# A decoder layer with routed experts: routing lists moved to a late item, half-page weight loads, bias products ahead of the last page, and one more unused product

## The diff under test

- Selection lists (`more_selections`, `more_products`, VectorE's `further_blocks`) move from item 0 to item 30; what item 0 itself needs of them stays ahead of it (`first_blocks`). The scatter of item 0 moves from behind page 2 to behind page 1.
- Half pages: pages 2 and 3 of expert 1 and pages 3 and 5 of expert 31 are read as two halves of 1 MB with a semaphore for each; in item 0 TensorE signals each half of pages 0 and 1 as read.
- Bias order: the bias products stand ahead of page 3 instead of behind it. Banks 0 and 1 are released each after its own last product of page 3; the last multiplication of the activation is done in two halves.
- One unused product of 264 columns over the full array is added in front of the rank products, behind the first copy of the turned rows. It writes bank 0, which the first item overwrites.
- Three semaphores become steps of VectorE's shared one (shown here as the table of steps alone).

```diff
--- before.py
+++ after.py
@@ -354,7 +353,7 @@
         once_steps = {
             "pe_steps": ("ab_made", "cum_ready", "oss_turned", "kpe_ready", "kpe_turned", "qlat_ready", "ltok_ready", "os_ready", "shw_ready", "os_turned", "shl_ready", "logits", "cols", "lg_ready"),
             "act_steps": ("abT_copied", "qk_sig", "v_sig", "x32_ready", "krow_copied", "kpe_copied", "osr_copied", "os_copied", "shrow_copied"),
-            "dve_steps": ("upad_zero", "qk_silu", "v_silu", "cum_read", "on_root", "kpe_rot", "shw_biased", "lT_copied", "sdiag_ready", "rsc_ready", "v8_ready", "e1h_ready", "m1_ready", "items_ready"),
+            "dve_steps": ("upad_zero", "bg_done", "bgm_ready", "qk_silu", "l2_rs", "v_silu", "cum_read", "on_root", "kpe_rot", "shw_biased", "lT_copied", "sdiag_ready", "rsc_ready", "v8_ready", "e1h_ready", "m1_ready", "items_ready"),
             "pool_steps": ("x32_zero",),
         }
 
...
@@ -429,6 +428,10 @@
 
         moe_read = sem("moe_read")
         gu_ready = sem("gu_ready")
+        half_read = sem("half_read")
+        HALVED = {1: (2, 3), NE - 1: (3, 5)}
+        LISTS = NE - 2
+        half_in = [sem(f"half_in{i}") for i in range(2)]
         sel_new = sem("sel_new")
         selg_new = sem("selg_new")
         gathered = sem("gathered")
@@ -489,6 +492,14 @@
                     sp.dma_start(slots[s], src).then_inc(slot_in[s], 16)
 
 
+            def load_half(c, e, s, h, n):
+                r = slice(2048 * h, 2048 * (h + 1))
+                if c < 4:
+                    src = wgu[bass.ds(e, 1), :, CH * c + r.start:CH * c + r.stop].rearrange("a p n -> p (a n)")
+                else:
+                    src = wdn[bass.ds(e, 1), c - 4, :, r].rearrange("a p n -> p (a n)")
+                sp.dma_start(slots[s][:, r], src).then_inc(half_in[n] if h else slot_in[s], 16)
+
             for c in range(RING):
                 sp.wait_ge(*used[NCH - RING + c])
                 load(c, 0, c)
...
@@ -505,8 +516,14 @@
             sp.wait_ge(stage("h2_turned"), 6)
             load(1, 1, RING + 1)
             for c in range(2, 6):
-                sp.wait_ge(moe_read, c - 1)
-                load(c, 1, (6 + c) % SLOTS)
+                if c in HALVED[1]:
+                    sp.wait_ge(half_read, c - 1)
+                    load_half(c, 1, (6 + c) % SLOTS, 0, HALVED[1].index(c))
+                    sp.wait_ge(moe_read, c - 1)
+                    load_half(c, 1, (6 + c) % SLOTS, 1, HALVED[1].index(c))
+                else:
+                    sp.wait_ge(moe_read, c - 1)
+                    load(c, 1, (6 + c) % SLOTS)
             with sp.Fori(0, GROUPS) as g:
                 for r in range(GROUP):
                     for c in range(6):
...
@@ -515,7 +532,11 @@
             for j in range(NE - 2, NE):
                 for c in range(6):
                     sp.wait_ge(moe_read, 6 * j + c - SLOTS + 1)
-                    load(c, j, (6 * j + c) % SLOTS)
+                    if c in HALVED.get(j, ()):
+                        load_half(c, j, (6 * j + c) % SLOTS, 0, HALVED[j].index(c))
+                        load_half(c, j, (6 * j + c) % SLOTS, 1, HALVED[j].index(c))
+                    else:
+                        load(c, j, (6 * j + c) % SLOTS)
             K = number_of_items(sp)
             with sp.If(K > NE):
                 with sp.Fori(NE, NJ) as j:
...
@@ -563,12 +584,20 @@
             pe.wait_ge(gtok_copied, 1)
             turn_gathered(0, 4).then_inc(g_turned, 1)
             more_gates((1, 2)).then_inc(stage("route"), 1)
-            def item(at, homes, first=False):
+            def item(at, homes, first=False, halved={}, lists=False):
                 pe.wait_ge(hg_ready, at(1, 1))
                 for c in range(4):
                     s, landed = homes[c]
+                    if c == 3:
+                        pe.wait_ge(sel_new, at(1, 2))
+                        for x in range(4):
+                            u, y = x // 2, x % 2
+                            pe_mm(bank[u][SLOT * y:SLOT * (y + 1), :], lhsT=pick[NE * u:NE * (u + 1), :],
+                                  rhs=brow[NE * u:NE * (u + 1), HALF * y:HALF * (y + 1)], start=False, stop=False, skip_group_check=True)
                     pe.wait_ge(slot_in[s], landed)
                     for kk in range(2):
+                        if kk == 1 and c in halved:
+                            pe.wait_ge(*halved[c])
                         k = 2 * c + kk
                         weights_k = slots[s][:, 2048 * kk:2048 * (kk + 1)]
                         for x in range(4):
@@ -576,26 +605,25 @@
                             mm = pe_mm(bank[x // 2][SLOT * (x % 2):SLOT * (x % 2 + 1), :],
                                        lhsT=hg[:, k % 4, SLOT * (k // 4):SLOT * (k // 4 + 1)],
                                        rhs=weights_k[:, HALF * x:HALF * (x + 1)],
-                                       start=(k == 0), stop=False, skip_group_check=True)
+                                       start=(k == 0), stop=(k == 7), skip_group_check=True)
+                            if k == 7 and x == 1:
+                                mm.then_inc(gu_ready, 1)
+                        if kk == 0 and first and c < 2:
+                            mm.then_inc(half_read, 1)
                     mm.then_inc(moe_read, 1)
-                    if first and c == 0:
-                        more_selections()
-                    if first and c == 1:
-                        more_products()
-                    if c == (2 if first else 0):
+                    if c == (1 if first else 0):
                         if first:
                             pe.wait_ge(stage("rest_in"), 128)
-                            pe.wait_ge(stage("rg_copied"), 1)
+                            pe.wait_ge(stage("blocks"), 2)
                         scatter(at)
+                    if lists and c == 1:
+                        pe.wait_ge(acc_added, at(4, 5))
+                        more_selections()
+                    if lists and c == 2:
+                        more_products()
+                        pe.wait_ge(stage("rg_copied"), 1)
 
                 pe.wait_ge(acc_added, at(4, 5))
-                pe.wait_ge(sel_new, at(1, 2))
-                for x in range(4):
-                    u, y = x // 2, x % 2
-                    mm = pe_mm(bank[u][SLOT * y:SLOT * (y + 1), :], lhsT=pick[NE * u:NE * (u + 1), :],
-                               rhs=brow[NE * u:NE * (u + 1), HALF * y:HALF * (y + 1)], start=False, stop=True, skip_group_check=True)
-                    if y == 1:
-                        mm.then_inc(gu_ready, 1)
                 gather_tile(2, GROW, True)
                 gather_prompt()
 
@@ -606,8 +634,8 @@
                       rhs=ident[:, SROW], start=True, stop=True).then_inc(selT_turned, 1)
                 pe.wait_ge(gtok_copied, at(1, 2))
                 turn_gathered(0, 2)
-                pe.wait_ge(act_ready, at(1, 1))
                 for y in range(2):
+                    pe.wait_ge(act_ready, at(2, 1 + y))
                     for q in (2 * y, 2 * y + 1):
                         mm = pe.transpose(bank[4 - 2 * y][:, P * q:P * (q + 1)], act_[:, P * q:P * (q + 1)], ident)
                     mm.then_inc(a_turned, 1)
@@ -616,6 +644,8 @@
                     s, landed = homes[4 + m // 4]
                     if m % 4 == 0:
                         pe.wait_ge(slot_in[s], landed)
+                    if m % 4 == 2 and 4 + m // 4 in halved:
+                        pe.wait_ge(*halved[4 + m // 4])
                     if m == 0:
                         pe.wait_ge(actT_ready, at(2, 1))
                     if m == 2:
@@ -629,7 +659,8 @@
 
             def fixed(j):
                 n = range(6 * j, 6 * j + 6)
-                item(lambda m, a: m * j + a, [(i % SLOTS, moe_base[i % SLOTS] + 16 * (i // SLOTS + 1)) for i in n], j == 0)
+                item(lambda m, a: m * j + a, [(i % SLOTS, moe_base[i % SLOTS] + 16 * (i // SLOTS + 1)) for i in n], j == 0,
+                     {c: (half_in[i], 16 if j == 1 else 32) for i, c in enumerate(HALVED.get(j, ()))}, j == LISTS)
 
             def grouped(g, r):
                 n = range(6 * (2 + r), 6 * (2 + r) + 6)
...
@@ -707,8 +738,8 @@
                     V.tensor_tensor(pair, pair, banks[:, b:b + 2, 0:T], ALU.add).then_inc(acc_added, 1)
 
             choose(slice(0, 1)).then_inc(sel_new, 1)
-            further_blocks()
-            def item(j):
+            first_blocks()
+            def item(j, lists=False):
                 n = [0]
 
                 def after(ins):
@@ -725,17 +756,24 @@
                                           rr[r, i, bass.ds(j, 1)], gg[r, i, bass.ds(j, 1)], ALU.is_equal, ALU.mult)
                 ins.then_inc(selg_new, 1)
                 add(j)
-                dve.wait_ge(gu_ready, j * 2 + 1)
+                if lists:
+                    further_blocks()
+                dve.wait_ge(gu_ready, j + 1)
```

(43 more changed lines are left out.)

## What the kernel has to compute

```python
def moe_ffn(h, lw):
    logits = h.astype(jnp.float32) @ lw['w_router'].astype(jnp.float32) + lw['b_router'].astype(jnp.float32)
    top_v, top_e = lax.top_k(logits, TOP_K)
    gate = jax.nn.softmax(top_v, axis=-1).astype(h.dtype)
    ...
    def run_block(args):
        xb, e = args
        gu = xb @ lw['w_gu'][e] + lw['b_gu'][e]
        gt = jnp.minimum(gu[:, :D_EXPERT], SWIGLU_LIMIT)
        up = jnp.clip(gu[:, D_EXPERT:], -SWIGLU_LIMIT, SWIGLU_LIMIT)
        act = (up + 1.0) * gt * jax.nn.sigmoid(SWIGLU_ALPHA * gt)
        return act @ lw['w_dn'][e] + lw['b_dn'][e]

    y_pad = lax.map(run_block, (h_pad, blk_e)).reshape(n_slots, h.shape[1])
    y_sorted = y_pad[slot] * gate.reshape(M)[order][:, None]
    return jax.ops.segment_sum(y_sorted, tok_sorted, num_segments=N)
```

## The kernel as it stood

| | |
|---|---|
| time, median of 3 runs (lowest to highest) | 1558.06 us (1557.46 to 1559.52) |
| time of the profiled execution | 1556.49 us |
| span of the profiled execution | 1554.7 us |
| granted TensorE clock, mean | 0.998 |
| PE busy | 1487.4 us, 96% |
| DVE busy, ACT busy | 485.9 us, 333.9 us |
| chain that ended last, over the span | PE 75%, DMA 15%, DVE 7% |
| from 560 us on: waits of PE for pages of w_gu are in the chain from | 1195.79 us |
| DMA rate, 900 to 1100 us | 429 GB/s, busy share 1.01 |
| activation turns (L612), wait of PE for the activation | 5.3 us in 30 items |
| bias products of the last item | 1525.12 to 1526.21 us |

### Profiler output for the unedited kernel

The page is one execution under the profiler, slowest core; times in us unless marked ns, Lnnn a source line. Parts: engine busy times, 40 slices in busy tenths (PEclk is TensorE's granted clock), DMA queues, the critical chain, the costliest instruction groups (busy, mean ns, idle before and its releaser), DMA issues.

```text
span 1554.7 us, 24429 instructions
## 1 busy us (share of the span) xinstructions
PE 1487.4 (96%) x9773; PEld 781.1 (50%) x9773; DVE 485.9 (31%) x1134; ACT 333.9 (21%) x792; POOL 6.8 (0%) x13
## 2 busy tenths in 40 slices
PE   6999889999999999999999999999999999999996
PEld 5788786776677686433333333333333333333333
DVE  2666557223301024331232222312322222221324
ACT  2432551223311103111111111111111111111113
POOL 0000000000000000000000000000000000000000
PEclk9999999999999999999999999999999999999999
DMA  9848543544599956999999999999999999999994
GB/s 395 348 163 343 212 165 156 211 135 125 198 320 375 349 247 227 363 423 426 429 428 428 428 429 429 428 430 428 428 428 430 427 429 428 429 427 430 428 428 180
DMA packets 60167, 541.39 MB, mean 348 GB/s; under 512 B 7202, under 2 KB 11810, under 8 KB 29506
## 3 DMA queue, kind: packets, MB, share of 16 engines
q1 hardware_dynamic: 59378, 534.65, 83.4%
q0 software_dynamic: 720, 5.76, 0.9%
HBM read 533.54 MB, written 6.84 MB: 348 GB/s over the span
## 4 chain that ended last, share of the span: by engine, by line
PE 75%; DMA 15%; DVE 7%; issue 2%; ACT 1%; SPq 0%; ACTq 0%; DVEq 0%
PE banks L576 22%; DMA ring<-w_gu 13%; PE banks L624 12%; PE banks L1385 9%; PE banks L927 5%; PE banks L556 4%; PE banks L1209 2%; DMA ring<-wpre 2%; DVE regA L734 2%; PE banks L595 2%; PE banks L1141 2%; PE banks L1025 2%; PE banks L846 2%; PE banks L1234 1%; DVE regA L732 1%
## 5 line engine op out<-in xcount | busy, mean ns | idle before, releaser
L576 PE MATMUL banks<-ring,regA 128*64 128x512 f32 x1536 | 342.6, 594 | 6.7 <-DMA ring<-w_gu 6.7
L576 PEld LDWEIGHTS banks<-ring,regA 128*64 128x64 f32 x1536 | 107.6, 137 | 221.0 <-issue 204.4
L707 DVE TENSOR_TENSOR regB<-regB,banks 128x528 f32<-128x528 f32 x128 | 81.5, 698 | 327.6 <-PE banks L556 327.6
L624 PE MATMUL banks<-ring,regC 128*64 128x512 f32 x768 | 170.1, 595 | 1.2
L673 ACT ACTIVATE regA<-regA 128x512 f32<-128x512 f32 x32 | 20.1, 630 | 524.4 <-DVE regA L729 524.4
L729 DVE TENSOR_SCALAR regA<-banks 128x512 f32<-128x512 f32 x32 | 22.1, 691 | 338.7 <-PE banks L595 338.7
L624 PEld LDWEIGHTS banks<-ring,regC 128*64 128x64 f32 x768 | 54.3, 137 | 101.5 <-issue 95.7
L531 PE MATMUL banks<-regC,regA 128*64 128x512 f32 (+1 forms) x396 | 97.1, 607 | 0.0
L927 PE MATMUL banks<-low,ring 128*128 128x264 f32 x320 | 72.2, 387 | 0.9 <-ACT regC L1631 0.9
L556 PE MATMUL banks<-regA,regC 64*128 64x264 f32 x512 | 71.6, 409 | 0.0
L927 PEld LDWEIGHTS banks<-low,ring 128*128 128x128 f32 x320 | 60.5, 190 | 12.1 <-issue 1.9
(11 more groups left out here) (519 smaller groups left out, 1730.4 us busy)
## 6 DMA issues: line engine op xcount, KB each, us to landing
ring<-w_gu SPq DMA_DIRECT2D x96, 2048.0 KB, 25.7
ring<-w_dn SPq DMA_DIRECT2D x48, 2048.0 KB, 27.6
ring<-wpre SPq DMA_DIRECT2D x41, 2048.0 KB, 13.2
regC<-w_gu SPq DMA_DIRECT2D x16, 2048.0 KB, 25.4
low<-w_gu SPq DMA_DIRECT2D x16, 2048.0 KB, 25.7
ring<-kvT SPq DMA_DIRECT2D x64, 256.0 KB, 4.6
ring<-kv SPq DMA_DIRECT2D x64, 256.0 KB, 6.2
regC<-w_dn SPq DMA_DIRECT2D x8, 2048.0 KB, 29.1
```

The lines of the kernel that those rows point to most:

```text
L576: mm = pe_mm(bank[x // 2][SLOT * (x % 2):SLOT * (x % 2 + 1), :], lhsT=hg[:, k % 4, SLOT * (k // 4):SLOT * (k // 4 + 1)], rhs=weights_k[:, ...
L624: mm = pe_mm(bank[5][SLOT * y:SLOT * (y + 1), :], lhsT=actT[:, m % 4, SLOT * (m // 4):SLOT * (m // 4 + 1)], rhs=slots[s][:, D * (m % 4) + ...
L707: V.tensor_tensor(pair, pair, banks[:, b:b + 2, 0:T], ALU.add).then_inc(acc_added, 1)
```

## Forecast, written ahead of the run

Weight transfers were taken to bound the late expert loop. Item 0 -3.0, bias order -1.2 and lists in item 30 +1.7 sum to -2.5 us, giving 1555.5 us, 8 in 10 between 1553.2 and 1557.9.

## Measured

Run time went up by 1.0%.

The changed kernel takes 1574.39 us (median of 4 runs, 1572.26 to 1583.21) against 1558.79 us for the kernel before beside it: a ratio of 1.0105, 95% interval 1.0081 to 1.0129. It is slower by 1%, where 0.2% faster was forecast. The profiled execution took 1572.26 us, with a span of 1570.4 us.

The account below looks back on a forecast made before the run.

Parts of the forecast that it names:

- the bias products fall into the wait before page 3: Transfer-bound part of the expert loop: bias products (about 1.1 us) use the page wait, so down products start some 1.2 us sooner.
- the transfers decide the end: Late routed-expert loop: TensorE has caught up with a full weight stream, so two items take 58.7 us, 29.4 each.
- without its lists item 0 is 3.0 us earlier: Item 0: list products, 3.1 us, leave; activation saves about 0.2, unused product costs about 0.3; stream and loop 3.0 us earlier.
- the lists cost item 30 4.4 us: Item 30: list products take 3.1 us and waiting for six small VectorE copies an estimated 1.3 us, together 4.4 us.
- slack would absorb part of it: Late loop: two items' 2.2 us of slack plus 0.5 of saved waits leave 1.7 us of the list cost.
- The strongest rival named, an open list chain of 9 us: Item 30: VectorE's list chain lies open around the products, takes 9 us; kernel ends at 1560.5 us; no separate chance given.
- The unused product: Routing, in front of the rank products: the added product costs about 0.3 us.
- Half pages: Last pages: loading them in halves hardly matters, since TensorE is late and not the data; no size given.

## Afterwards

### Why the prediction was wrong, and what made the kernel slower

**The main cause.** TensorE needs 29.10 us per item in the changed kernel instead of 28.26 us, because the bias products stand ahead of page 3 there. With that order alone in the kernel before, an item took 29.01 us on TensorE and the kernel 1573.02 us (ratio 1.0073 to the kernel before); with it alone taken out of the changed kernel, an item took 27.96 us and the kernel 1559.22 us (0.9991). So the order costs 0.75 us per item by itself and 1.14 us beside the other changes, which save 0.30 us per item where the bias products stand behind page 3. The reason is what the bias products run beside. They are 32 rows deep, two at rows 0 to 31 of the array and two at rows 32 to 63. Behind page 3 they were followed by the gather's first products, which use 9 rows from row 64 on, and both ran at the same time. The timeline of TensorE in the kernel before (start us, us, engine, line, operation, tiles, rows and columns, count; L595 bias, L531 gather):

```profile
948.07 0.66 PE L595 MATMUL banks<-regC,regA 32*64 32x512 f32 x4
948.10 0.64 PE L531 MATMUL banks<-regC,regA 9*64 9x512 f32 x2
948.55 0.61 PE L595 MATMUL banks<-regC,regA 32*64 32x512 f32 x4
948.58 2.46 PE L531 MATMUL banks<-regC,regA 9*64 9x512 f32 x10
950.97 0.33 PE L604 MATMUL banks<-low,regA 128*128 128x128 f32 x1
```

The starts of bias and 9-row gather lie 0.03 us apart; bias and whole gather take 2.90 us (948.07 to 950.97). In the changed kernel (L595 bias, L605 pages, L552 gather):

```profile
950.10 1.09 PE L595 MATMUL banks<-regC,regA 32*64 32x512 f32 x8
951.11 0.65 PE L605 MATMUL banks<-ring,regA 128*64 128x512 f32 x2
...
954.70 2.94 PE L552 MATMUL banks<-regC,regA 9*64 9x512 f32 x12
957.57 0.33 PE L632 MATMUL banks<-low,regA 128*128 128x128 f32 x1
```

The bias products take 1.01 us alone (950.10 to 951.11), and the gather still 2.87 us without them (954.70 to 957.57). So behind page 3 they were nearly free for TensorE, and ahead of it they are not: their neighbours there use all 128 rows. The Trainium skill (TensorE: Matmul & The Clock Gate, Part 3, The mechanism) says that matmuls in different row groups of the array overlap, with starts some 4 ns apart. By that rule, products over rows 0 to 63 and from row 64 on share their time, and the trace agrees in kind, with 0.03 us between starts.

The test of it: with the 9-row part of the gather moved up beside the bias products, both still ahead of page 3, the pair took 1.03 us, the rest of the gather 1.74 us, an item 27.96 us, and the kernel 1555.78 us.

**The sum of the loop.** In the changed kernel the last down product starts 15.8 us later, at 1546.18 instead of 1530.40. The parts add up: item 0 ends 2.85 us earlier; 31 periods at 0.84 us more are +26.0; the kernel before took 888.09 us from its first down product to its last, 12.0 us more than 31 times 28.26, of which the waits for pages themselves are 9.4, and these 12.0 are gone; the lists add 4.6 us in item 30. -2.85 + 26.0 - 12.0 + 4.6 = 15.8.

**The step that failed: that the bias products fall into the wait before page 3, so that the down products start 1.2 us sooner.** It took the work of an item as fixed whatever its order, and the wait as given; and it priced the new order in the transfer-bound part alone, and in the items before, which TensorE decides, at nothing. The runs showed 0.84 us more per item on TensorE, 26.0 us in 31 items, and the wait was gone. The measured steps in one item: pages 1 to 3 with the bias products between the last two take 11.62 us where the three pages took 10.45, that is 1.02 for the bias products and 0.15 for one more break in the row of page products; the stretch from page 3 to the down product shrinks only from 5.12 to 4.79 us. Net +0.84 us, on TensorE. The stretch shrinks so little because two chains ran side by side there and were nearly equal. In the kernel before, the chain of waits goes from the bias products through VectorE's four steps of the activation (L729, L731, L732, L734):

```profile
948.75 0.43 PE banks L595 x4
...
949.80 0.69 DVE regA L731
...
951.25 1.06 DVE regA L734
...
952.35 0.66 PE banks L612 x4
```

In the changed kernel it goes through the gather (L552), ScalarE's copy of it (L706) and the turns of that copy (L564):

```profile
954.77 2.90 PE banks L552 x12
...
957.69 0.61 ACT regA L706
...
958.34 0.44 PE banks L564 x2
```

Taking 1 us off the head of one chain bared the other after 0.33 us.

**That the transfers decide the end: true of the kernel before, and no longer true after.** In the kernel before, TensorE's 28.26 us gained 1.1 us per item on the 29.4 us of the pages, and it caught up with them after some 20 items: its first wait for a page ends at 1227.89 us. At 29.10 us it gains 0.27 us per item, 8.4 us in 31 items, which does not make up the lead that the stream has at the start, some 22 us by the same count; no page wait is left in the loop. So a loop can end in page waits and still lose time to extra work on the other engine, even where the extra is less than the difference of the two periods. What TensorE had to spare over the whole loop was 12.0 us, 0.39 us per item, and not the 1.1 us per item of the late part; the new order took 0.84.

**That without its lists item 0 is 3.0 us earlier: near in number (2.85 us), partly by luck.** Item 0 starts 0.21 us earlier, against 0.3 later as forecast. From its first page product to its down product it took 24.80 us before and 22.16 us after; with the bias products put back behind page 3 it took 21.09 us. So lists and split activation save 3.71 us there, against 3.3 forecast, and the bias products take 1.07 of it back. The stream ended 1.9 us earlier (near 1527.6 us instead of 1529.5, by the share of its last stretch), which bought nothing here, since TensorE was late.

**That the lists cost item 30 4.4 us: right in size in the changed kernel.** The item took 33.72 us, 4.6 more than its neighbours. The estimated wait of 1.3 us for VectorE's copies is there, in the changed kernel's timeline:

```profile
1507.62 1.09 PE L595 MATMUL banks<-regC,regA 32*64 32x512 f32 x8 [1.31 <-DVE regA L2449]
```

That slack would absorb part of it was wrong here: on a TensorE-bound loop all of it counts. With the bias products back behind page 3 the loop did end in page waits, and there the slack worked: item 30 was 6.58 us longer than the 27.96 us that TensorE needs, and items 30 and 31 took 62.50 us together, only 3.77 more than the two before them (58.73). So the slack took off 2.81 us, against 2.7 forecast. The 6.58 us are more than the 4.4 forecast also because TensorE's clock fell in item 30 (rows in the last section). The strongest rival named, an open list chain of 9 us, did not come; the loss came from elsewhere.

**The unused product, forecast at 0.3 us: too small to be seen.** Item 0 starts at 617.30 us instead of 617.51, and without the product the changed kernel took 1574.56 us against 1574.39.

**Half pages and the rest.** With lists, half pages, split activation and unused product but the old bias order, the kernel was as fast as before within the interval (0.9991, 0.9968 to 1.0015, that is -5.0 to +2.3 us; the forecast for these parts, -3.0 + 1.7 = -1.3 us, can be neither confirmed nor excluded). What the half pages do by themselves was not tried. In the changed kernel they cannot matter at the end, since the last page had landed long before TensorE came to it.

### What to carry to other kernels

Before a small product is moved, look at the timeline for what starts within a few hundredths of a microsecond of it on other rows of the array: here the four bias products cost 0.03 us beside such a partner, and 1.01 us between products over all rows. If such a product must move, try moving its partner too. And in a loop where two engines' periods lie within some per cent of each other (here 28.3 and 29.4 us), price every item's change on both, and count the slack over the whole loop: 0.84 us per item turned the limit over although the periods were 1.1 us apart.

### What the runs showed of the hardware that had not been expected

The granted clock of TensorE can fall in the routing ahead of item 0, where its products are narrow (9 rows, or 8 columns). In the profiled execution of the kernel before with the bias order alone changed, by stretch (its length; busy us of PE, PEld, DVE, ACT, POOL; granted clock, DMA share, GB/s):

```profile
606.00:608.00 2.00, 2.00 (x11) 0.93 (x12) 1.68 (x9) 2.00 (x4) 0.00 (x0) 0.96 0.94 401
608.00:610.00 2.00, 2.00 (x9) 0.93 (x8) 1.72 (x9) 0.42 (x2) 0.00 (x0) 0.50 1.24 310
...
622.00:626.00 4.00, 4.00 (x21) 1.64 (x19) 0.01 (x1) 1.38 (x3) 0.00 (x0) 0.64 0.00 0
626.00:630.00 4.00, 4.00 (x20) 1.24 (x21) 1.56 (x5) 1.10 (x1) 0.00 (x0) 1.00 0.02 4
```

The clock is 0.50 (1.2 instead of 2.4 GHz) from 608 us until after 622, and item 0 starts at 625.95 us, 8.4 us later than in the profiled execution of the kernel before, where the clock stayed at 1.00. TensorE was busy without a gap when it fell; it came back after the unused products and the gather of item 0. The 25 executions of the kernel before are in line with such falls: 10 have a mean clock of 0.993 or less and take 1562.22 us or more, the other 15 take 1561.09 us or less. An execution that was not profiled does not show where its clock fell. Whether the added unused product makes the fall rarer stays open: of 4 executions each with and without it, 1 had a mean clock of 0.990 or less.

A second fall is in item 30 of two kernels. Behind the list products (32 rows, 17 columns) and 1.31 us of waiting for VectorE's copies the clock went down; so it was with the bias products back behind page 3:

```profile
1494.00:1497.00 3.00, 2.24 (x8) 0.82 (x10) 0.60 (x4) 0.00 (x0) 0.00 (x0) 0.78 1.01 431
1497.00:1500.00 3.00, 3.00 (x10) 0.62 (x6) 0.00 (x0) 0.00 (x0) 0.00 (x0) 0.65 1.00 426
```

The products of page 3 took 5.35 us there, and 5.28 us with bias products and 9-row gather both ahead of page 3. In the changed kernel, with the same list products and the same wait, the clock stayed at 1.00 and they took 3.58 us. So lists moved to a late item can cost some 1.7 us more than their own time, in the clock of the products behind them.
